# The first mixer's output projection as seven block products with sums

## The diff under test

With the tokens cut into two tiles, the features into two halves (blocks x11, x12, x21, x22) and the weight matrix into four blocks (b11, b12, b21, b22), the product of 4 x 8 matmuls becomes seven block products of 4 matmuls each, on four sums of weight blocks and four sums of token blocks. VectorE makes the sums; ScalarE copies the first product out of its bank. The order of TensorE changes: products "11" and "s3" stand between the attention steps, the two halves of `second_values(0)` stand where the first halves of output products 2 and 3 stood, and five products stand behind the last attention step; nothing stands between them and norm "2". The loads of two expert matrices (spare, third) wait for product "s1", whereas one into the ring (m = 0) and the fourth go ahead.

```diff
@@ TensorE
-            e_project(0, range(4))
+            out_product(0, "11", range(HALF))
             pair_outputs(1)
             pair_transposes(2)
-            e_project(1, range(4))
+            out_product(0, "s3", range(HALF))
             pair_outputs(2)
-            e_project(2, range(4))
+            second_values(0, range(HALF))
             pair_transposes(3)
-            e_project(3, range(4))
+            second_values(0, range(HALF, CH))
             pair_outputs(3)
-            for i in range(4):
-                e_project(i, range(4, 8))
+            for name in ("12", "s2", "s1", "s4", "22"):
+                out_product(0, name, range(HALF))
             slots_read(2)
-            second_values(0)
@@ the seven products, now for both layers
+            def out_product(l, name, chunks):
+                b11, b12, b21, b22 = out_weights(l)
+                t1, t2 = out_sums if l else even_sums
+                x1, x2, x3, x4 = token_sums_of(l)
+                x, w = {
+                    "11": (out_tokens(l, 0, 0), b11), "s3": (x3, b12), "12": (out_tokens(l, 1, 0), b21), "s2": (x2, t2),
+                    "s1": (x1, t1), "s4": (x4, b22), "22": (out_tokens(l, 1, 1), b11)}[name]
+                for c in chunks:
+                    out_needs(l, name, c)
+                    last = mm(bank[OUT_BANK[l][name]][:, :], x[:, c, :], w[:, c, :], c == 0, c == HALF - 1)
@@ VectorE
             dve.wait_ge(bias_out, 16)
+            for name in ("t1", "t2", "t3"):
+                out_sum(0, name)
             for half in "ab":
                 evacuate_filler(dve, False, f"k1{half}")
...
             gated("mix1")
+            out_sum(0, "x3")
             pair_normalise(2)
             pair_logits(3)
+            out_sum(0, "t4")
             pair_normalise(3)
+            for name in ("x1", "x2", "x4", "x1 end", "x2 end", "x4 end"):
+                out_sum(0, name)
             norm("2")
@@ VectorE, norm "2" now as norm "5"
+            def add_left_and_first(l):
+                dve.wait_ge(s_act, 2 * WHOLE + 2 if l else 1)
                 step(v.tensor_tensor(part_of_h(0, 0), part_of_h(0, 0), out_first, ALU.add))
+                add_out(l, "12", 0, 0)
+                out_made(dve, l, "s2")
+                v.tensor_tensor(out_sum2, out_bank(l, "s2"), out_first, ALU.add).then_inc(o_sums, 1)
+                out_summed(dve, l, "s2 read")
+                out_made(dve, l, "s1")
+                step(v.tensor_tensor(out_sum4, out_bank(l, "s1"), out_sum2, ALU.add))
                 v.tensor_tensor(part_of_h(0, 1), part_of_h(0, 1), out_sum4, ALU.add)
+                step(v.tensor_tensor(out_sum2, out_bank(l, "s3"), out_sum2, ALU.add))
                 step(v.tensor_tensor(part_of_h(1, 1), part_of_h(1, 1), out_sum4, ALU.add))
                 step(v.tensor_tensor(part_of_h(1, 0), part_of_h(1, 0), out_sum2, ALU.add))
+                step(v.tensor_tensor(part_of_h(1, 1), out_bank(l, "s3"), part_of_h(1, 1), ALU.add))
+                add_out(l, "s4", 0, 1)
@@ SyncE
                 if l == 0:
                     sp.wait_ge(ya_set, 2)
                     sp.wait_ge(e_pv_ps, PAIRS)
+                    sp.dma_start(fourth_slot, rows_of(FOURTH)).then_inc(fourth_in, 16)
+                    load_expert(l, 0, -RING)
+                    out_made(sp, 0, "s1")
...
                 sp.dma_start(spare_slot, rows_of(SPARE)).then_inc(spare_in, 16)
                 sp.dma_start(third_slot, rows_of(THIRD)).then_inc(third_in, 16)
-                if l == 0:
-                    sp.dma_start(fourth_slot, rows_of(FOURTH)).then_inc(fourth_in, 16)
```

More of the change, by code:

```diff
@@ L199, in encoder, with four_chunks @@
         sgub = a.take(4 * P).rearrange("p (g q) -> p g q", g=4)
+        HALF = CH // 2
+        def four_chunks(cols):
+            return cols.rearrange("p (c q) -> p c q", c=HALF)
+        even_sums = [four_chunks(a.take(HALF * 512)) for _ in range(2)]
+        even_x = (four_chunks(two_of(q4)[:, 0:HALF * P]), four_chunks(two_of(q4)[:, HALF * P:2 * HALF * P]),
+                  four_chunks(late_slot[:, 3 * 512:4 * 512]), nrm[:, 0, 0:HALF, :])
         mem_rows = scratch[:, 0:TILES * D].rearrange("p (t d) -> p t d", t=TILES)
@@ L539, in encoder @@
         R_MIX0, R_X0, R_MOE0, R_MIX1, R_X1, R_MOE1 = (4 * i for i in range(6))
+        PROJECTED = {at: 4 * i for i, at in enumerate((R_X0, R_MOE0, R_X1, R_MOE1))}
         R_MOE = [R_MOE0, R_MOE1]
@@ L567, in encoder, with out_made @@
         OUT_ORDER = ("11", "s3", "12", "s2", "s1", "s4", "22")
-        OUT_BANK = {"11": 6, "s3": 5, "12": 7, "s2": 0, "s1": 1, "s4": 2, "22": 0}
+        OUT_BANK = ({"11": 6, "s3": 7, "12": 2, "s2": 3, "s1": 0, "s4": 4, "22": 1},
+                    {"11": 6, "s3": 5, "12": 7, "s2": 0, "s1": 1, "s4": 2, "22": 0})
+        EVEN_SUM = {name: n + 1 for n, name in enumerate(("t1", "t2", "t3", "x3", "t4", "x1", "x2", "x4", "x1 end", "x2 end",
+                                                          "x4 end", "s2 read"))}
         OUT_SUM = {"t1": 1, "t2": 2, "t3": 3, "x3": 4, "x1": 5, "x2": 6, "x4": 7, "t4": 8, "x1 end": 9, "x2 end": 10, "x4 end": 11,
                    "s2 read": 12}
-        def out_made(eng, name):
-            eng.wait_ge(s_ps, 2 * len(PRODUCT) * WHOLE + 1 + OUT_ORDER.index(name))
+        def out_made(eng, l, name):
+            eng.wait_ge(s_ps, (2 * WHOLE + 1 if l else 0) * len(PRODUCT) + 1 + OUT_ORDER.index(name))
         def product_bank(values, name):
@@ L694, in late @@
                     sp.dma_start(late_slot[:, half[n]], rows_of(LATE)[:, half[n]]).then_inc(late_in, 16)
-                for m in range(MATRICES - 6):
+                for m in range(1 if l == 0 else 0, MATRICES - 6):
                     if m == RING // 2:
                         if l:
-                            out_made(sp, "22")
+                            out_made(sp, l, "22")
                             sp.dma_start(fourth_slot, rows_of(FOURTH)).then_inc(fourth_in, 16)
@@ L702, in experts @@
                         else:
-                            sp.wait_ge(proj, R_MIX0 + 4)
+                            out_made(sp, l, "22")
                         borrowed(0, early_in)
@@ L713, in experts @@
                     if m == RING + l:
-                        sp.wait_ge(proj, (R_X0 if l == 0 else R_X1 - 4) + 4)
+                        sp.wait_ge(proj, PROJECTED[(R_X0, R_X1)[l]] + 4)
                         late(0)
@@ L1015, in made @@
         def made(eng, i, values, product, turns):
-            eng.wait_ge(s_ps, len(PRODUCT) * set_of(i, values) + PRODUCT[product] + turns * (4 * len(PRODUCT)))
+            eng.wait_ge(s_ps, len(PRODUCT) * (set_of(i, values) + 1) + PRODUCT[product] + turns * (4 * len(PRODUCT)))
         def first_read(eng, i, values, turns):
-            eng.wait_ge(s_act, set_of(i, values) + 1 + turns * 4)
+            eng.wait_ge(s_act, set_of(i, values) + 2 + turns * 4)
         def dve_read(eng, i, values, what, turns, back=0):
@@ L1025, in summed, with out_summed, out_weights, out_tokens @@
             eng.wait_ge(w_sums, 8 * (hd - 1) + 4 * values + x + turns * 16)
[L1027 to L1032, removed]
+        def out_summed(eng, l, name):
+            eng.wait_ge(o_sums, len(EVEN_SUM) + OUT_SUM[name] if l else EVEN_SUM[name])
+        def out_weights(l):
+            top, low = (slot((W_OA, W_OO)[l] + n).rearrange("p (j n) -> p j n", j=HALF) for n in range(2))
             left, right = slice(0, 512), slice(512, 1024)
             return top[:, :, left], top[:, :, right], low[:, :, left], low[:, :, right]
-        def out_tokens(half, t):
-            return oyT[:, half * HALF:(half + 1) * HALF, t * P:(t + 1) * P]
+        def out_tokens(l, half, t):
+            return (oyT if l else yT)[:, half * HALF:(half + 1) * HALF, t * P:(t + 1) * P]
+        def token_sums_of(l):
+            return (x1, x2, x3, x4) if l else even_x
         def head_slot(n):
@@ L1253, in second_pass, with first_out_product @@
                             copy(two(last_hidT), bank[2][:, :]).then_inc(s["hT_sb"], 1)
+            def first_out_product(l):
+                out_made(act, l, "11")
+                copy(out_first, bank[OUT_BANK[l]["11"]][:, :]).then_inc(s_act, 1)
             norm("m")
@@ L1274, in _ @@
             pair_out(0)
[L1275 to L1280, removed]
             def next_values_out(t):
@@ L1286, in next_values_out @@
                 nc.scalar.activation(xv[1][:, t, :], bank[NEXT_VALUES_BANK[t]][:, :], ACT.Copy, scale=root("m", t))
-            norm("2", lambda: next_values_out(0))
+            pair_exps(3)
+            pair_pT_out(2)
+            pair_out(1)
+            first_out_product(0)
+            pair_pT_out(3)
+            pair_out(2)
+            next_values_out(0)
+            pair_out(3)
+            norm("2")
             next_values_out(1)
@@ L1327, in _ @@
             o_head(C_HEADS - 1, False)
-            out_made(act, "11")
-            copy(out_first, bank[OUT_BANK["11"]][:, :]).then_inc(s_act, 1)
```

(139 more changed lines are left out.)

8 lines of the change are left out of this document (2 added, 6 removed).

## The computation

```python
def even_mixer(h, w_in, w_out, ...):            # layer 0
    z = h @ w_in
    u, va, q, k, v = jnp.split(z, ...)
    ya = spatial_gating(jax.nn.gelu(u), jax.nn.gelu(va), ...)          # (256, 512)
    yb, _ = banded_attention(q, k, v, ...)                             # 8 heads of 64: (256, 512)
    return jnp.concatenate([ya, yb], axis=-1) @ w_out                  # (256, 1024) @ (1024, 1024)

h = h + even_mixer(rms_norm(h, ln_mix[0]), ...)
h = h + cross_attention(rms_norm(h, ln_cross[0]), mem_n, ...)          # 4 heads over 256 memory rows
h = h + hier_moe(rms_norm(h, ln_ffn[0]), ...)                          # 16 experts
```

## Where the time went without the edit

| | before |
|---|---|
| time, median of 3 runs (lowest to highest) | 956.45 us (955.92 to 956.63) |
| the profiled execution's own time | 958.19 us |
| its span | 955.5 us |
| TensorE matmul busy (PE) | 935.8 us, 98% |
| VectorE busy (DVE) | 381.5 us, 40% |
| ScalarE busy (ACT) | 200.4 us, 21% |
| chain that ended last | PE 91%, DMA 7%, DVE 1% |
| granted TensorE clock | 0.999 of full speed |

### Profiler output for the unedited kernel

How to read it: one execution, slowest core, us unless ns; L and a number is a source line. 1 busy time by engine, 2 the same in 40 slices (tenths; PEclk the granted TensorE clock), 3 DMA queues, 4 the chain that set the end, 5 groups by cost and what they waited for, 6 DMA issues and landing times.

```text
span 955.5 us, 12418 instructions
## 1 busy us (share of the span) xinstructions
PE 935.8 (98%) x4970; PEld 584.4 (61%) x4970; DVE 381.5 (40%) x792; ACT 200.4 (21%) x405; POOL 20.4 (2%) x42
## 2 busy tenths in 40 slices
PE   9999999999999999999999999999999999999996
PEld 5578745863333333387999999999576533333332
DVE  3322522352121212166665667665544511212124
ACT  3000721343122221121011011100124321212102
POOL 0110000000000000000000000000000000000000
PEclk9999999999999999999999999999999999999999
DMA  9994229469999999999786557652875899999994
GB/s 339 315 351 152 89 104 430 170 264 366 409 431 427 428 426 419 395 289 243 199 210 150 143 141 193 166 186 104 352 295 211 318 410 420 427 429 419 418 419 169
DMA packets 119750, 282.53 MB, mean 296 GB/s; under 512 B 5126, under 2 KB 83286, under 8 KB 108696
## 3 DMA queue, kind: packets, MB, share of 16 engines
q1 hardware_dynamic: 118256, 278.18, 79.1%
q0 software_dynamic: 1168, 3.40, 1.1%
q10 hardware_dynamic: 280, 0.31, 0.1%
HBM read 280.76 MB, written 1.11 MB: 295 GB/s over the span
## 4 chain that ended last, share of the span: by engine, by line
PE 91%; DMA 7%; DVE 1%; issue 0%; ACT 0%; SPq 0%; POOL 0%; DVEq 0%; POOLq 0%; ACTq 0%
PE banks L1434 84%; DMA ring<-expert_w_up_in 7%; PE banks L1437 4%; PE banks L1909 2%; DVE scratch L2817 0%; DVE h L2312 0%; DVE nrm L2449 0%; DVE nrm L2398 0%; SPq L675 0%; POOL var L1373 0%; DVE scratch L884 0%; DVE late L866 0%; ACT late L873 0%; POOLq L115 0%; DVE late L960 0%
## 5 line engine op out<-in xcount | busy, mean ns | idle before, releaser
L1434 PE MATMUL banks<-ring,scratch 128*64 128x512 f32 (+2 forms) x1696 | 421.9, 568 | 6.0 <-DMA ring<-expert_w_up_in 5.2
L1434 PEld LDWEIGHTS banks<-ring,scratch 128*64 128x64 f32 (+1 forms) x1696 | 159.5, 147 | 211.3 <-issue 210.5
L1434 PE MATMUL banks<-late,ring 128*128 128x256 f32 (+1 forms) x704 | 119.9, 330 | 0.4 <-ACT late L873 0.4
L1434 PEld LDWEIGHTS banks<-late,ring 128*128 128x128 f32 x704 | 107.5, 191 | 10.9 <-issue 1.5
L1065 ACT ACTIVATE scratch<-banks 128x512 f32<-128x512 f32 (+4 forms) x84 | 57.8, 702 | 268.8 <-PE banks L1437 180.6
L1434 PE MATMUL banks<-scratch 128*128 128x128 f32 (+5 forms) x492 | 110.5, 390 | 1.5 <-DVE scratch L2817 1.5
L2811 DVE TENSOR_SCALAR scratch<-banks 32x1024 f32<-32x1024 f32 x28 | 34.2, 1223 | 190.8 <-PE banks L1434 190.6
L1434 PEld LDWEIGHTS banks<-scratch 128*128 128x128 f32 (+2 forms) x492 | 60.8, 173 | 44.6 <-issue 38.5
L1434 PE MATMUL banks<-ring,late 128*128 128x512 f32 (+3 forms) x288 | 84.6, 442 | 0.0
L1434 PE MATMUL banks<-scratch,ring 128*128 128x128 f32 (+1 forms) x464 | 68.3, 304 | 0.0
L1434 PEld LDWEIGHTS banks<-scratch,ring 128*128 128x128 f32 x464 | 62.7, 191 | 4.9 <-DMA ring<-xkv_w_in 0.9
(11 more groups left out here) (213 smaller groups left out, 673.7 us busy)
## 6 DMA issues: line engine op xcount, KB each, us to landing
ring<-expert_w_gate_in SPq DMA_DIRECT2D x22, 2048.0 KB, 15.7
ring<-expert_w_down_in SPq DMA_DIRECT2D x18, 2048.0 KB, 14.1
ring<-odd_w_in_in SPq DMA_DIRECT2D x72, 512.0 KB, 6.6
ring<-expert_w_up_in SPq DMA_DIRECT2D x16, 2048.0 KB, 17.1
ring<-expert_w_down_in SPq DMA_DIRECT2D x40, 512.0 KB, 9.8
ring<-expert_w_up_in SPq DMA_DIRECT2D x32, 512.0 KB, 10.2
scratch<-expert_w_gate_in SPq DMA_DIRECT2D x4, 2048.0 KB, 10.0
ring<-expert_w_gate_in SPq DMA_DIRECT2D x16, 512.0 KB, 7.6
```

The source lines that it names most:

```text
L1434: return giving_back(nc.tensor.matmul(dst, lhsT, rhs, start=start, stop=stop))
```

## Expected

TensorE was taken to bound the kernel where the change acts. Four matmuls less (3.5 us), with 0.1 us allowed for the seam, gave 956.45 - 3.4 = 953.0 us, between 951.9 and 954.6; chance of faster by over 0.2% 0.88.

## Measured

New time over old: 0.9975, so close to no change.

The changed kernel takes 954.33 us (median of 20 runs, 952.97 to 956.44) where the kernel before takes 956.45 us (median of 20 runs beside it, 955.16 to 959.9). The ratio is 0.9975 with a 95% interval of 0.9968 to 0.9983: faster by 2.4 us, with an interval of 1.6 to 3.1 us (the ratio times 956.45). Run beside the kernel before a second time, it had a ratio of 0.998 (0.9967 to 0.9994), which is 1.9 us (0.6 to 3.2).

What follows compares the result with a forecast made beforehand.

Steps and rivals of the forecast that it cites:

- the four matmuls that the seven products save: TensorE in the first mixer: four of 32 matmuls dropped at 0.87 us each, 3.5 us less.
- The seam: Last product to norm "2": addition of "22" (0.69 us) covered by eight turns, rest by `second_values(1)`; 0.1 us allowed.
- a way to the slow side: Late output matrix, or "x3" and "t4" delaying softmax: two attention steps stall 2 to 3 us each, seam bare 1.5; about 959 us.
- VectorE off the path: Weight and token sums fit VectorE's idle times, the first three (6 us) into 10.46 us before 86.00.
- A weight sum: On VectorE, a sum of 2,048 columns should take about 2.0 us, since 1,536 take 1.485.
- The seven additions behind product "s1": On VectorE after 146.1 us, about 0.73 us each, ending at 151.2, before product "22" ends at 153.1.
- The later loads: Output-weight ring slots free 2 us later, two loads start 10 us later; absorbed, DMA engines half idle until the experts.
- The loads move with TensorE, and its idle time for them stays 5.2 us: In the experts, slots that TensorE frees start the loads; its idle time for them stays 5.2 us in all.

## Afterwards

### Why the prediction was right, and where its sum was off

The forecast was 953.0 us, range 951.9 to 954.6, faster. Measured: 954.33 us, inside the range but 0.3 us from its upper end; 2.4 us faster by the ratio (1.6 to 3.1), where 3.4 were expected.

**The main cause is the four matmuls that the seven products save, and it held.** The forecast put 0.87 us on each, 3.5 us in all. With four matmuls left out of the old kernel and nothing else changed, the stretch between two fixed points in the mixer shrank by 3.44 us (52.65 to 49.21) and the time fell by 3.5 us (2.3 to 4.8). With four matmuls put back into the changed kernel, the stretch was 53.42 us, and the time 0.9 us (0 to 1.6) above the kernel before. So the matmuls are all of the gain, and the rest of the change is a cost of 0.77 us.

**The seam was mis-sized.** The forecast allowed 0.1 us for all that the change adds on the path; measured in the mixer are 0.77 us (53.42 - 52.65). The turned rows of the norm, which now follow the last product without other work between, took 0.21 us more (1.95 for 1.74), as foreseen in kind: the second tile's rows wait for the addition that starts at 153.50. Two costs were not in the sum. The outputs of the third pair of heads waited 0.34 us for ScalarE and came 0.41 us later on the path. Behind that wait stands VectorE, as the rows read: the token sum "x3", 0.69 us, was put ahead of the third pair's normalisation, and so of the fourth pair's softmax, after which ScalarE copies the turned probabilities, 0.72 us later than before; no run moved "x3" alone. The forecast had this only as a way to the slow side, with 2 to 3 us for each step. And the idle time ahead of the first product grew from 0.34 to 0.50 us, 0.15 us on the path; its cause is not shown.

**VectorE off the path: right, with a sum mis-sized by a misread row.** A weight sum was put at 2.0 us; it took 2.29 us. The forecast took 1.485 us as the time of an operation on 1,536 columns, but that is the mean of a group with two shapes. With the shapes apart, the profile of the kernel before has:

```profile
L2913 DVE TENSOR_TENSOR scratch<-ring,scratch 128x1536 f32<-128x1536 f32 x14 | 24.5, 1749 | 0.0
```

So 1,536 columns take 1.75 us, and the other seven of the group, of 768 columns, 0.95 us. The kernel before even had sums of 2,048 columns, in its second layer, at 2.28 us each. The slip cost nothing, because the room was larger than needed: three sums still fitted between 75.29 and 82.1 us, and 3.5 of the 10.5 us of idle time were left. The Trainium skill (VectorE: DVE Perf Modes, the section on the TRN2 errata) gives (N + 151)/0.96 ns for such an operation, 2,291 ns at 2,048 columns, and this trace agrees. Both weight matrices had landed when VectorE came to them: no idle time stands before 75.29. The seven additions behind product "s1" were to end at 151.2 us and did at 151.6, ahead of the last product's end (153.4).

**The later loads: right, though with less room than stated.** The forecast called the DMA engines half idle there; from 140 to 205 us they were busy 69% of the time in the kernel before. The two loads of expert matrices (spare and third) were issued at 146.6 and 146.9 us instead of 135.8 and 136.2, and the DMA engines were idle again from about 179 to 188 us, ahead of the experts.

**"The loads move with TensorE, and its idle time for them stays 5.2 us": right in the sum of one trace, but not a thing to count on.** The changed kernel's idle time for expert matrices was 4.5 + 0.9 = 5.4 us, in a second trace 4.5 + 1.4 = 5.9; with three matmuls less 6.8, with six less 4.7. The new part is a wait for the last down matrices of the first layer, which cost the changed kernel 1.29 us of its path in one trace and 1.78 in the other. It was absent in the one trace taken with 2 MB of loads, half each of two matrices, left out; as it comes and goes with full loads too, that does not show that the 2 MB were the reason. It is not caused by the later loads alone: the old kernel with three matmuls less and the old order of loads had it too. Nor by the advance alone: with six matmuls less, 5.4 us ahead, TensorE did not wait. From 255 to 380 us the changed kernel's trace has the DMA engines at 421 to 428 GB/s (windows of 40 to 45 us), so the weights arrive just in time or a little late; the kernel before has the same mean over this stretch, 425 GB/s. By the Trainium skill (DMA: Bandwidth & Descriptors, "Where 436 GB/s comes from") the ceiling of the ports is 435 GB/s, and these rows stay just under it. The same section of the Trainium skill has the HBM side, some 358 GB/s, bind for transfers from HBM; with the one core that runs here the measured rate is above that, and the measurement decides. Whether the change makes this wait more frequent is open: it was in both traces of the changed kernel and in one of the five other traces with full loads.

The steps that fell short are thus the 0.1 us for the seam, which measured 0.77 us, and the idle time for loads that was to stay as it was. With the measured seam the forecast's sum gives 3.44 - 0.77 = 2.7 us, which lies inside the measured 1.6 to 3.1 us; the forecast 3.4 us does not. What remains, 0.3 us, is below what the times can tell. A loss of that size fits the wait for the last down matrices, but the second layer's waits for up matrices differ between the two traces by as much the other way (3.1 us before, 2.1 after).

### What to carry to other kernels

Where TensorE runs without a gap, a product made of seven half-sized ones is worth its matmuls at full price, if the sums fit into idle time of VectorE that the rows show; but each added operation has to be followed through VectorE's order to the next thing on which TensorE waits, as 0.7 us put ahead of a softmax came back as 0.41 us on the path. Before the mean of a group of rows is used as a price, its shapes have to be told apart: here a mean of 1.485 us stood for operations of 1.75 and of 0.95 us. Work that used to fill the time behind the last product (here the values of the next layer) should be kept for that place, or its absence priced (0.21 us here). In a kernel that later meets a saturated stream of loads, expect part of a gain of a few microseconds to go there in some executions, and take more than one trace before a cause is put down for it.

### What the runs showed of the hardware

TensorE's clock fell to half in the middle of the program in two of the ten traces taken (the kernel before, the changed one twice and seven others), both times at the router of the first layer. With four matmuls less (us, PE busy with count, granted clock, DMA share, GB/s):

```profile
201.00:202.00 1.00, 1.00 (x10) 1.00 0.64 115
202.00:203.00 1.00, 0.75 (x8) 1.00 0.73 180
203.00:204.00 1.00, 1.00 (x9) 0.84 0.81 328
204.00:205.00 1.00, 1.00 (x6) 0.50 1.02 434
205.00:206.00 1.00, 1.00 (x7) 0.50 1.21 516
206.00:207.00 1.00, 1.00 (x6) 0.50 1.01 426
207.00:208.00 1.00, 0.79 (x8) 0.95 0.91 377
```

A DMA share above 1.00 cannot be a busy share, so the two DMA columns of such short windows are not used here. The granted clock goes from full (2.4 GHz) to 0.50 (1.2 GHz) while the engine is busy, with an idle time of only 0.25 us just before; what it did before that were transposes and the router's matmuls of 20 columns. The same 28 instructions of the chain took 4.94 us there and 3.41 us in the kernel before, in whose trace the clock stayed full. In the changed kernel with its last product made twice, the clock was at half from about 209.5 to 215.5 us, which cost 4.76 + 17.34 - 3.41 - 15.94 = 2.75 us on the chain. The Trainium skill (TensorE: Matmul & The Clock Gate, Part 1) has just these two levels, which the rows agree with if 0.84 and 0.95 are means of windows in which the level changed. The router is the same code in all ten kernels, so such a fall is a spread on the measured times that no diff explains. The timed runs point the same way: of the changed kernel's 20, the eight with a mean granted clock of 0.998 took 953.5 us on average, and the six with 0.994 to 0.996 took 955.7 us.
